# Expert loop of a two-layer trunk: 27 steps instead of 28, with ten mixed steps and another order

## What was changed

The sequence of the steps is another one. The widths of the kinds, the number of slots and all code of the steps stay; what is derived from the sequence follows (NS 28 to 27, MIXED 8 to 10, SMALL 20 to 24, T steps 17 to 14, D 2 and Q 1 as before). The 24 experts with the fewest tokens now have 32 places, where it was 20.

```diff
 U = 4
-SEQUENCE = "TMMTTTTTMTTTTMTTTTMDMMTTMTDQ"
+SEQUENCE = "TMMTMTTMTTMTTMTMTMTMDTMTTDQ"
 WIDTHS = {"T": [64, 64], "D": [128], "M": [64, 32, 32], "Q": [32] * 4}
 STATIC, DOUBLE = 2, SEQUENCE.count("D")
 MIXED, QUADS = SEQUENCE.count("M"), SEQUENCE.count("Q")
 SMALL = 2 * MIXED + 4 * QUADS
 M0 = NE - 3 * MIXED - 4 * QUADS
```

## The program it belongs to

```python
N_EXPERTS, TOP_K, D_EXPERT, D_MODEL = 64, 8, 256, 1024
...
scores = jax.nn.sigmoid((xt @ w_router).astype(jnp.float32))
_, idx = lax.top_k(scores + router_bias, TOP_K)
gate = jnp.take_along_axis(scores, idx, axis=-1)
gate = gate / jnp.sum(gate, axis=-1, keepdims=True) * ROUTE_SCALE
...
hb = jax.nn.silu(xb @ w_gate[e]) * (xb @ w_up[e])
return hb @ w_down[e]
...
routed = jnp.zeros((T, D)).at[tok_sorted].add(g_sorted[:, None] * yb[dest])
shared = (jax.nn.silu(xt @ ws_gate) * (xt @ ws_up)) @ ws_down
return (routed + shared).reshape(shp)
```

## The kernel as it stood

| what | value |
|---|---|
| time, median of 3 runs (lowest to highest) | 1513.34 us (1512.91 to 1513.72) |
| the profiled execution, its span | 1513.58 us, 1511.8 us |
| TensorE matmul busy | 1391.0 us, 92% |
| VectorE, ScalarE busy | 587.7 us (39%), 331.2 us (22%) |
| bytes moved, mean rate over the span | 514.54 MB, 340 GB/s |
| gate-up products (L1143), busy and idle before them | 406.4 us; 34.1 us, of it 32.3 us for w_up |
| down products (L1166), gather (L1131), combine (L1175), busy | 204.4, 168.4, 149.0 us |
| w_gate, w_up, w_down of an expert | 1024 KB each, 128 issues each |

### One profiled run, no edit

One profiled execution on the slowest core, in us unless ns is written; L12 is line 12 of the kernel. 1 busy time (PEld: TensorE's weight loads), 2 busy tenths in 40 slices (PEclk: granted clock), 3 DMA queues, 4 the chain that ended last, 5 costly groups with the idle time before them and its releaser, 6 DMA issues.

```text
span 1511.8 us, 22444 instructions
## 1 busy us (share of the span) xinstructions
PE 1391.0 (92%) x9065; PEld 685.0 (45%) x9065; DVE 587.7 (39%) x1300; ACT 331.2 (22%) x626; POOL 106.2 (7%) x158
## 2 busy tenths in 40 slices
PE   4799898999999999899899988899999999998994
PEld 1345557444444444344444445473444444453441
DVE  1125635333334343333446155353343333333333
ACT  1101423112222122121310334221222212121122
POOL 3400000000000000000221053100000000000002
PEclk9899989999999999999999999999999999999998
DMA  9997744799999999999985445748999999999992
GB/s 327 363 337 246 272 186 169 297 420 419 414 419 419 419 416 417 395 419 418 394 273 198 136 170 179 280 165 360 415 418 416 418 419 419 417 402 421 418 416 112
DMA packets 106249, 514.54 MB, mean 340 GB/s; under 512 B 9578, under 2 KB 10773, under 8 KB 56097
## 3 DMA queue, kind: packets, MB, share of 16 engines
q1 hardware_dynamic: 100112, 498.03, 82.9%
q0 software_dynamic: 6032, 15.06, 3.0%
HBM read 507.68 MB, written 2.24 MB: 337 GB/s over the span
## 4 chain that ended last, share of the span: by engine, by line
PE 73%; DMA 15%; DVE 5%; ACT 3%; SPq 2%; issue 1%; POOL 0%; DVEq 0%; ACTq 0%
PE bank L1143 26%; PE bank L755 11%; DMA big<-in_w_up_dram 11%; PE bank L1166 9%; PE bank L1131 7%; PE bank L1175 6%; PE bank L743 4%; DMA big<-in_w_in_attn_dram 2%; PE bank L1084 1%; DMA big<-in_w_ada_dram 1%; PE bank L770 1%; PE bank L1093 1%; PE bank L723 1%; DMA big<-in_w_down_dram 1%; ACT big L1377 1%
## 5 line engine op out<-in xcount | busy, mean ns | idle before, releaser
L1143 PE MATMUL bank<-big 128*32 128x512 f32 (+2 forms) x2304 | 406.4, 614 | 34.1 <-DMA big<-in_w_up_dram 32.3
L1143 PEld LDWEIGHTS bank<-big 128*32 128x32 f32 (+2 forms) x2304 | 134.6, 128 | 299.7 <-issue 299.7
L1166 PE MATMUL bank<-big 128*32 128x512 f32 (+1 forms) x1152 | 204.4, 597 | 1.3 <-DMA big<-in_w_down_dram 1.3
L755 PE MATMUL bank<-big,hT 128*128 128x512 f32 (+1 forms) x416 | 177.8, 588 | 7.8 <-DMA big<-in_w_in_attn_dram 7.8
L1131 PEld LDWEIGHTS bank<-onehot,big 128*128 128x128 bf16 x2688 | 151.2, 98 | 43.6 <-issue 43.3
L1131 PE MATMUL bank<-onehot,big 128*128 128x128 bf16 x2688 | 168.4, 219 | 0.0
L1448 ACT ACTIVATE big<-bank,sl 128x512 bf16<-128x512 f32 x108 | 74.2, 687 | 360.5 <-PE bank L1166 360.5
L1175 PE MATMUL bank<-big,back 128*128 128x512 bf16 x648 | 149.0, 379 | 0.0
L1892 DVE TENSOR_TENSOR big<-big,bank 128x256 f32<-128x256 f32 x56 | 23.6, 422 | 298.6 <-ACT big L1440 298.6
L1918 DVE SCALAR_TENSOR_TENSOR xn<-bank,sl,big 128x512 f32<-128x512 f32 x108 | 81.1, 751 | 128.8 <-ACT big L1448 128.8
L755 PEld LDWEIGHTS bank<-big,hT 128*128 128x128 f32 x416 | 80.1, 194 | 103.9 <-issue 94.1
(11 more groups left out here) (314 smaller groups left out, 1070.9 us busy)
## 6 DMA issues: line engine op xcount, KB each, us to landing
big<-in_w_gate_dram SPq DMA_DIRECT2D x128, 1024.0 KB, 10.0
big<-in_w_up_dram SPq DMA_DIRECT2D x128, 1024.0 KB, 12.1
big<-in_w_down_dram SPq DMA_DIRECT2D x128, 1024.0 KB, 14.2
big<-in_w_ada_dram SPq DMA_DIRECT2D x23, 2048.0 KB, 12.0
big<-in_w_in_rec_dram SPq DMA_DIRECT2D x8, 2048.0 KB, 11.8
big<-in_w_in_attn_dram SPq DMA_DIRECT2D x4, 2048.0 KB, 16.7
big<-in_w_out_attn_dram SPq DMA_DIRECT2D x2, 2048.0 KB, 11.3
big<-in_w_out_rec_dram SPq DMA_DIRECT2D x2, 2048.0 KB, 11.7
```

The costliest lines, as they stand in the source:

```text
L755: mm = pe.matmul(bk[:, 0:w.shape[2]], hT[:, c, g * P:(g + 1) * P], w[:, c, :], start=(c == 0), stop=(c == KC - 1))
L1143: mm = pe.matmul(gub[r, :], hg[:, b, c, r], gu_slot[RING[l][(n0 + q) % U]][:, :, c, :], start=(c == 0), stop=(c == KC - 1))
L1166: mm = pe.matmul(yb[half][r, :], hsT[:, f, r], d_slot[(n0 + q) % U][:, f, half * 512:(half + 1) * 512], start=(f == 0), stop=(f == 1))
```

## Timing with the edit

The kernel now needs 0.77% more time.

The changed kernel takes 1525.13 us (median of 4 runs, 1523.19 to 1525.41) against 1513.12 us before: a ratio of 1.0077, 95% interval 1.0061 to 1.0093. It is slower by about 12 us.

A forecast was written before the change was run, and what follows sets the result against it. Weight transfers were taken to bind the expert loops; about 5 us won from slow transfers and about 5 us lost at the layers' ends summed to close to nothing, giving 1514 us, between 1508 and 1519.

The forecast's parts named there:

- the transfers bind the loops: Expert loops: weights bind first, 64 experts of 3 x 1024 KB a layer, about 480 us at 419 GB/s; TensorE needs 435.
- the step itself is worth almost nothing: Expert loops: the removed 16.1 us step was mostly paid from TensorE's waits for w_up, so removing it alone gains almost nothing.
- the four slots should come free early enough nearly everywhere: about 5 us less in both layers: Weight slots in the loops: no run of more than two T, so slots free early; about 5 us less in both layers.
- The tail: Loop end: 112.7 us of TensorE steps against 110.1 us of loads; about 2.6 us behind, twice, about 5 us more.
- the stalls of the transfers: Loop stretches below 419 GB/s, around the D between M steps and elsewhere, counted as a gain of about 5 us.
- the lag of TensorE: End of each layer's loop: TensorE ends about 2.6 us behind the stream, twice, counted as about 5 us more.
- the loops before could still win 5 us: Slow transfers in the old loops: 2.2 us around the D, 1.1 us in the second layer, perhaps 2 us in smaller dips.

## Review

### Why the prediction was wrong

The kernel became 12 us slower (ratio 1.0077), where 1514 us and no change were forecast. The main cause is the place of the first lone expert. M is a step of three experts, T of two, D of one, and each step takes TensorE about 16 us. In M, D, T, M the loads for D and T are done sooner than their steps, the four weight slots are full, and the transfers stand until TensorE is through with the T: 4.2 us in the first layer and 4.3 in the second, against 0.8 and 1.2 us behind the first D of the kernel before. In a loop that the transfers bind, this is lost for good. With the new end alone in the old composition the kernel took 1521.84 us, ratio 1.0059; with the new composition and the old end 1516.83 us, ratio 1.0021. In 27 steps without the first lone expert the first layer's loop took 442.2 us from its first M to its last step, where the changed kernel took 447.5 and the one before 443.0.

- That the transfers bind the loops was right. One step less took 13.8 us off TensorE's busy time, and its waits for w_up rose from 32.3 to 60.7 us. That the step itself is worth almost nothing was right too: with ten M in 27 steps, the old end and throw-away matmuls in the waits that hold the clock up the ratio was 1.0004 (0.9992 to 1.0016).
- The step that failed is "the four slots should come free early enough nearly everywhere: about 5 us less in both layers". It was argued from runs of T, and the new order has short runs. But the long runs of T had little to give: before, the transfers ran at 418 and 419 GB/s there (440 to 480 and 520 to 560 us). And the step was not followed through D T M, the pattern that the change makes. The M's third pair of gate and up loads goes into the T's first slot, and that comes free at 656.97 us, 41 us after the M before the D got its weights, while the loads queued by then were served by 654. The mean rate over the loops fell by 3 and 5 GB/s, about 8 us, instead of rising.
- The tail was named as the cost: from the last M that waits to the Q (the last step, of four experts) TensorE needs 112.7 us for seven steps, the loads 110.1, so 2.6 us a layer. TensorE took 115.9: an M's gate-up at 8.48 instead of 7.07 us, and a T that waited 1.15 us because its second pair could be issued only when the M had done. But the count of steps after the last wait was not the mechanism: with the D moved six places earlier, only four steps were left and the kernel took 1523.61 us. The stop of the transfers went with the D (4.6 us in the first layer). In the sum the stalls of the transfers stood as won and the lag of TensorE as lost, two terms of opposite sign; here they are one thing, for where TensorE is behind, full slots stop the transfers (4.2 us within the 115.9).
- The clock of TensorE was left out. After it stands for weights, the granted clock falls from its upper level (2.4 GHz) to the lower (1.2 GHz) for a part of the gate-up: its mean was 0.83 during one that followed 4.34 us of standing, and 7.07 us become 8.4 to 10.0. Such long gate-ups of an M stand 13 times in the changed kernel and 5 times in the one before. An M holds three of four slots, so a late end of its gate-up holds back the next loads, and the transfers dip (328 GB/s over 3 us behind one such M). With throw-away matmuls put into those waits, the ratio of the changed kernel went from 1.0077 to 1.0048, and of ten M with the old end from 1.0021 to 1.0004. By these two it is 2.6 to 4.4 of the 12 us (0.0017 and 0.0029 of 1513 us), a rough size, since the intervals of each pair touch; in an order with two Q the same took 1.0040 to 1.0005, clear of the intervals. The Trainium skill's page "TensorE: Matmul & The Clock Gate" (section "HAM oscillation — how this bites in real kernels") says that waits for loads put the clock back and that the next work starts slow. The runs agree, and they show the price also where TensorE is not the bound: through the slots that it frees late.
- That the loops before could still win 5 us was too much. The best orders in these runs, with and without the change's counts, come to 416 or 417 GB/s against 415 and 416, and none was measurably faster than the kernel before.

Open: 2.2 us of the 11.2 us between the two profiled spans lie between the loops, in code that the change does not touch. That stretch scatters by 2.6 us (292.5 to 295.1 us) over the six profiles of the two kernels and of four other orders, and from the Q to the next first M the kernel before took 302.9 us, the same order with throw-away matmuls 304.3. Whether the change has a part in it was not tried. That the number of slots makes the transfers stop was read from the time at which the sync engine issues the late load and from the orders; a fifth slot was not tried.

### What to carry to other kernels

When transfers bind a loop, do not count steps: follow the loads through the slots, and ask at each step which load goes into the slot that comes free last. A step that is short of loads but as long as the others stops the transfers where the load behind it needs a slot of the step just ahead; time in which the transfers stand is not won back later. An engine that waits a lot may run slower right after its wait, and if it frees the buffers, this slows the transfers too; some throw-away work in the wait showed this here and removed it.

### What the runs showed of the hardware that was not expected

- In the changed kernel twelve waits of 3.17 to 4.34 us ahead of a gate-up were each followed by 8.4 to 10.0 us in place of 7.07 us. Four waits of 2.47 to 2.62 us went either way: one of 2.50 us was followed by 8.77 us, the others by 7.07.
- Matmuls thrown away in the waits, 1.9 to 3.2 us at a time, left the kernel before, bound by transfers in these loops, as fast as it was (ratio 0.9992, 0.9984 to 1.0001). In an order with two Q such matmuls took 5 us off (1.0040 to 1.0005).
- The transfers hold 419 GB/s over 40 us with steps of two experts alone (520 to 560 us before) and with steps of two and of three (1220 to 1260 us in the changed kernel). A single late pair of 2 x 1024 KB was enough to take the rate down to 5 GB/s for 3 us.
